# A two-layer hybrid trunk on eight cores: first-pass order, x in two queues, and a final norm on GpSimd

## What was changed

1. Start: x's first tile is issued on two queues (even chunks by SyncE, odd ones by ScalarE, which also loads the parameters). All eight weight loads follow x's first chunk; the nine extra ones follow chunk 3 of the second tile, whose chunks now have semaphores of their own.
2. The first pass's squares have a ring of twelve buffers of their own; the second tile's are spread between the first tile's products. The second tile's A products come ahead of its u; its first A pair is taken side by side, chunk by chunk of the norm. The diagonal blocks of the wide convolution, three builds in a row before, are spread between the GLU products.
3. First pass, mixing: the first C pair (cc, cx) and the short convolution's sums come ahead of the wide convolution, with a buffer `V0`; the product with cb stays behind. One of the window means moves behind the second SiLU.
4. Passes with samples: the C copies of the other tiles go ahead of the samples' root on ScalarE.
5. End: the final norm of the last pass's first tile goes to GpSimd, two instructions a chunk, with its root in SBUF; table loads of Ln are taken early at the second tile's norm and behind the last gate.
6. SyncE brings the second block of GLU rows back before it sends out the third.

```diff
 def first_steps():
...
+    out = [s for c in range(8) for s in sq(t_a, c) + sums(t_a, c)] + rest(t_a)
+    out += [("u", "", i, t_a) for i in range(2)] + [("a", "", 0, t_a)] + sq(t_b, 0, 1) + [("a", "", 1, t_a)] + sq(t_b, 2, 3, 4)
+    out += [("a", "", 2, t_a)] + sq(t_b, 5, 6, 7) + sums(t_b, *range(8)) + rest(t_b)
+    return out + [("a", "", j, t_b) for j in range(3)] + [("u", "", i, t_b) for i in range(2)]
...
+        self.XQ = [carve("R", [512], BF16, lo=sums + i * 1024) for i in range(12)]
...
+        self.V0 = carve("R", [10, 128], F32, lo=5 * SEGW * 2)
...
 def mix_order(self, n):
         if n == 0:
-            out[4:4] = [("c", 0, t) for t in tiles]
+            out[0:0] = [("c", 0, t) for t in tiles]
             out += [("ln", 0, None), ("silu", 0, None)]
         else:
-            out += [("c", 0, tiles[0]), ("ln", 0, None)] + [("c", 0, t) for t in tiles[1:]] + [("silu", 0, None)]
+            out += [("c", 0, tiles[0]), ("ln", 0, None)] + [("c", 0, t) for t in tiles[1:]]
+            out += ([("ln_s", 0, None)] if seg else []) + [("silu", 0, None)]
...
 # TensorE
+                if n == 0 and m == 0 and t is SEG_TILES[0][1]:
+                    side_by_side([ag, av], fresh_rows(t), t.w, range(8), "all")
+                    return
...
+            for t in tiles if n == 0 else []:
+                cc(0, t)
+                cx(0, t)
             for g in range(6):
-                if n == 0 and g == 4:
-                    for t in tiles:
-                        cc(0, t)
-                        cx(0, t)
                 conv(n, g)
...
 # ScalarE
+                if what == "ple" and m == 7 and t is SEG_TILES[1][-1]:
+                    warm(AF.Ln)
...
+        nc.scalar.dma_start(out=self.PRM[:], in_=self.prm).then_inc(*M.dma("prm_in"))
+        for c in range(1, 8, 2):
+            nc.scalar.dma_start(out=self.H[:, c, t.h0:t.h0 + t.w], in_=self.xt[:, c, t.h0:t.h0 + t.w]).then_inc(*M.dma("x_in%d_t0" % c))
...
 # VectorE, mixing
+            if n == 0:
+                for t in tiles:
+                    gated_x(n, 0, t)
+                conv_c_rows(n, l, seg, 0)
...
+            else:
+                conv_c_products(n, seg, 0)
...
-                    for j in range(3):
-                        build_diag(0, j)
+                    build_diag(0, 0)
+                if n == 0 and what == "a" and (m, t.li) in ((0, 0), (0, 1), (1, 1)):
+                    if t.li == 0:
+                        build_diag(0, 1)
+                    else:
+                        build_diag(0, 2, m)
...
 # GpSimd
-        load(0)
-        load(1)
-        pool.wait_ge("x_in7", 0)
-        for i in range(2, NSLOT):
+        pool.wait_ge("x_in0_t0")
+        for i in range(NSLOT):
             load(i)
         nc.gpsimd.dma_start(out=self.PW[:], in_=self.pw).then_inc(*M.dma("pw_in"))
-        pool.wait_ge("x_in_t1")
+        pool.wait_ge("x_in3_t1")
...
+        for what, kind, m, t in STEPS[LAST] + TAIL[LAST]:
+            if what == "fo" and kind == "fin" and t.li == 0:
+                pool.wait_ge("rs", kind, LAST, t.idx)
+                h = self.H[:, m, t.h0:t.h0 + t.w]
+                chained(nc.gpsimd.tensor_tensor(h, h, self.root(kind, LAST, t), op=ALU.mult))
+                nc.gpsimd.tensor_scalar(h, h, self.gain(kind, LAST, m), None, op0=ALU.mult
+                                        ).then_inc(*M.inc("fo_pool", kind, LAST, m, t.idx))
...
 # SyncE
-            for c in range(8):
+            for c in range(0, 8, 1 if t.idx else 2):
...
-        nc.sync.dma_start(out=self.PRM[:], in_=self.prm).then_inc(*M.dma("prm_in"))
+        load_x(SEG_TILES[0][0])
         nc.sync.dma_start(out=self.BKF[:], in_=self.blk).then_inc(*M.dma("blk_in"))
         nc.sync.dma_start(out=self.MSK[:], in_=self.msk).then_inc(*M.dma("blk_in"))
-        load_x(SEG_TILES[0][0])
-        sp.wait_ge("x_in7", 0)
         nc.sync.dma_start(out=self.WT, in_=self.wt[0]).then_inc(*M.dma("wt_in", 0))
         load_x(SEG_TILES[0][1])
...
             shuffle_in(n, 0)
+            shuffle_in(n, 1)
             shuffle_out(n, 2)
-            shuffle_in(n, 1)
             shuffle_in(n, 2)
```

More of the change, by code:

```diff
@@ L137, in first_steps, with sq, sums @@
     t_a, t_b = SEG_TILES[0]
-    def squares(t):
-        return [("sq", "nx", c, t) for c in range(8)]
+    def sq(t, *cs):
+        return [("sq", "nx", c, t) for c in cs]
+    def sums(t, *cs):
+        return [("sum", "nx", c, t) for c in cs]
     def rest(t):
[L143 to L148, removed]
+        return [("norm", "nx", 0, t)] + [("nm", "nx", c, t) for c in range(8)]
+    out = [s for c in range(8) for s in sq(t_a, c) + sums(t_a, c)] + rest(t_a)
+    out += [("u", "", i, t_a) for i in range(2)] + [("a", "", 0, t_a)] + sq(t_b, 0, 1) + [("a", "", 1, t_a)] + sq(t_b, 2, 3, 4)
+    out += [("a", "", 2, t_a)] + sq(t_b, 5, 6, 7) + sums(t_b, *range(8)) + rest(t_b)
+    return out + [("a", "", j, t_b) for j in range(3)] + [("u", "", i, t_b) for i in range(2)]
 def later_steps(n):
@@ L213, in h_label @@
     if n + 1 <= 1:
-        return ("x_in%d" % c, t.idx) if t.idx == 0 else ("x_in_t%d" % t.idx,)
+        return ("x_in%d_t%d" % (c, t.idx),) if t.idx < 2 else ("x_in_t%d" % t.idx,)
     return "h", "ple", n - 1, c, t.idx
@@ L349, in rings @@
     def rings(self):
-        self.sig_of, self.sq_of, self.fin_of = {}, {}, {}
+        self.sig_of, self.sq_of, self.fin_of, self.first_of = {}, {}, {}, {}
         def ring(of, size):
@@ L360, in ring @@
             return put
-        sig, sq, fin = ring(self.sig_of, 2), ring(self.sq_of, NSQ), ring(self.fin_of, 8)
+        sig, sq, fin, first = ring(self.sig_of, 2), ring(self.sq_of, NSQ), ring(self.fin_of, 8), ring(self.first_of, 12)
         for n, (l, seg) in enumerate(PASSES):
@@ L369, in rings @@
                 elif what == "sq":
-                    sq((kind, n - 1, m, t.idx), ("sum", kind, n - 1, m, t.idx))
+                    first((kind, n - 1, m, t.idx), ("sum", kind, n - 1, m, t.idx))
             for what, j, t in self.mix_order(n):
@@ L410, in u_rows, with v_rows @@
         return self.UTW[n == 0][0:2]
+    def v_rows(self, n, j):
+        return self.V0 if n == 0 and j == 0 else self.V
     def window_rows(self, n):
@@ L428, in root @@
     def root(self, kind, n, t):
-        if kind == "mlp":
+        if kind == "mlp" or kind == "fin" and t.li == 0:
             return self.RS[:, t.lo:t.lo + t.w]
@@ L507, in sums @@
             key = (kind, n, c, t.idx)
-            q = self.FQ[self.fin_of[key][0]] if kind == "fin" else self.SQ[self.sq_of[key][0]]
+            if n < 0:
+                q = self.XQ[self.first_of[key][0]]
+            else:
+                q = self.FQ[self.fin_of[key][0]] if kind == "fin" else self.SQ[self.sq_of[key][0]]
             nc.tensor.matmul(pb[:, 0:t.w], self.ONB[:], q[:, 0:t.w],
@@ L518, in mix_rows, with fresh_rows, rows @@
             return lambda k: self.N[:, k, t.lo:t.lo + t.w]
+        def fresh_rows(t):
+            def rows(k):
+                pe.wait_ge("n", "nx", -1, k, t.idx)
+                return self.N[:, k, t.lo:t.lo + t.w]
+            return rows
         def a_step(n, what, kind, m, t):
@@ L536, in a_step @@
                 elif m == 0:
[L537 to L541, removed]
+                    side_by_side(us, fresh_rows(t), t.w, range(8), "all")
             elif what == "gate":
@@ L778, in square @@
         def square(kind, n, c, t):
-            q = ring(*((self.FQ, self.fin_of) if kind == "fin" else (self.SQ, self.sq_of)), (kind, n, c, t.idx))
+            if n < 0:
+                q = ring(self.XQ, self.first_of, (kind, n, c, t.idx))
+            else:
+                q = ring(*((self.FQ, self.fin_of) if kind == "fin" else (self.SQ, self.sq_of)), (kind, n, c, t.idx))
             act.wait_ge(*h_label(kind, n, c, t))
@@ L806, in u_copy, with ln_root, ln_samples @@
             ins.then_inc(*M.inc("us", n, i, t.idx))
+        def ln_root(n, sfx, rstd):
+            act.wait_ge("var" + sfx, n)
+            nc.scalar.activation(rstd, rstd, AF.Ln, bias=self.CST[:, 0:1]).then_inc(*M.inc("lnvar" + sfx, n))
+            act.wait_ge("lnvar" + sfx, n)
+            nc.scalar.activation(rstd, rstd, AF.Exp, scale=-0.5).then_inc(*M.inc("rstd" + sfx, n))
         def ln(n, seg):
             warm(AF.Ln)
[L810 to L816, removed]
+            nc.scalar.activation(self.M2, psum("ln_s", n)[:, 0:128], AF.Square).then_inc(*M.inc("m2", n))
+            ln_root(n, "", self.RSTD)
+            if seg == 1:
+                nc.scalar.activation(self.LNS[:, 0, :], psum("ln_ss", n)[:, 0:16], AF.Square).then_inc(*M.inc("m2_s", n))
+            else:
+                warm(AF.Tanh)
+        def ln_samples(n):
+            ln_root(n, "_s", self.LNS[:, 1, :])
             warm(AF.Tanh)
@@ L856, in mixing @@
                     ln(n, seg)
+                elif what == "ln_s":
+                    ln_samples(n)
                 elif what == "silu":
@@ L883, in step @@
```

(73 more changed lines are left out.)

## The computation

```python
def trunk_layer(h, p_i, st_a, st_p, st_c, pos0, ...):
    n = rms_norm(h, g_mix)
    z = n @ w_in                                   # 1024 -> 2176
    a_v, a_g, u_b, c_b, c_c, c_x = split(z)        # 384, 384, 256, 384, 384, 384
    glu = a_v * sigmoid(a_g)
    ya = causal_depthwise_conv(concat(st_a, glu), conv_a_w) + conv_a_b      # width 31
    out_a = silu(layer_norm(ya, ln_a_g, ln_a_b))
    pooled = multiscale_pool(concat(st_p, u_b), pos0)   # means over 2, 4, 8, 16 positions, minus the token
    out_b = einsum("btgc,gcd->btgd", pooled, pool_w) * pool_scale
    out_c = c_b * causal_depthwise_conv(concat(st_c, c_c * c_x), conv_c_w)  # width 3
    h = h + concat([out_a, out_b, out_c]) @ w_out
    h = h + square(relu(rms_norm(h, g_mlp) @ w_up)) @ w_down                # 1024 -> 4096 -> 1024
    gate = sigmoid(rms_norm(h, g_ple) @ w_ple_gate)
    return h + gate * (p_i @ w_ple_proj)
# two layers, then a final rms_norm; the new states are returned too
```

## The kernel as it stood

| | before |
|---|---|
| time, median of 3 runs | 1558.1 us (1556.71 to 1670.47) |
| profiled execution: its own time | 1554.25 us |
| profiled execution: span of the slowest core (core 6) | 1553.2 us |
| spans of the eight cores | 1540.0 to 1553.2 us |
| TensorE busy | 1478.5 us (95%) |
| VectorE busy | 761.5 us (49%) |
| ScalarE busy | 571.9 us (37%) |
| GpSimd busy | 443.9 us (29%) |
| chain that ended last, by engine | PE 86%, DVE 5%, DMA 4%, issue 3%, ACT 1% |

### One profiled run, no edit

One profiled execution on the slowest core, in us unless ns is written; L12 is line 12 of the kernel. 1 busy time (PEld: TensorE's weight loads), 2 busy tenths in 40 slices (PEclk: granted clock), 3 DMA queues, 4 the chain that ended last, 5 costly groups with the idle time before them and its releaser, 6 DMA issues.

```text
span 1553.2 us, 25547 instructions; the slowest of 8 cores (1540.0 to 1553.2 us)
## 1 busy us (share of the span) xinstructions
PE 1478.5 (95%) x8696; PEld 840.4 (54%) x8770; DVE 761.5 (49%) x1318; ACT 571.9 (37%) x1135; POOL 443.9 (29%) x661
## 2 busy tenths in 40 slices
PE   4799999999899999999999999999998999999996
PEld 1354444445665666666565544444566566666654
DVE  4464433432876444372368444343187644433267
ACT  2355543002253653211235544300225365321045
POOL 1514351112612551111441625111161255111110
PEclk9899999999999999999999999999999999999998
DMA  8727554455536548435466455445553754553643
GB/s 174 132 60 173 78 92 70 88 80 88 103 57 98 78 69 150 70 57 94 72 104 115 72 83 90 73 85 80 89 104 64 93 78 68 87 84 81 124 109 111
DMA packets 116636, 142.74 MB, mean 92 GB/s; under 512 B 50496, under 2 KB 59616, under 8 KB 116448
## 3 DMA queue, kind: packets, MB, share of 16 engines
q0 software_dynamic: 59408, 106.08, 45.0%
q1 hardware_dynamic: 57104, 35.04, 8.3%
HBM read 232.13 MB, written 16.95 MB: 160 GB/s over the span
## 4 chain that ended last, share of the span: by engine, by line
PE 86%; DVE 5%; DMA 4%; issue 3%; ACT 1%; SPq 0%; DVEq 0%; POOL 0%; ACTq 0%; POOLq 0%
PE pb L471 49%; PE pb L696 28%; PE pb L484 5%; DMA R<-gd 2%; PE pb L509 1%; DMA WS<-w_in 1%; PE pb L554 1%; PE pb L569 1%; DMA H<-xt 1%; DVE H L929 1%; DVE RS L1089 1%; DVE RS L1090 0%; DVE R L1074 0%; DVE R L1100 0%; SPq L1377 0%
## 5 line engine op out<-in xcount | busy, mean ns | idle before, releaser
L471 PE MATMUL pb<-N,WS 128*128 128x384 bf16 (+2 forms) x3588 | 632.2, 337 | 14.6 <-DVE R L1100 7.2
L471 PEld LDWEIGHTS pb<-N,WS 128*128 128x128 bf16 x3616 | 354.6, 98 | 284.5 <-issue 20.1
L696 PE MATMUL pb<-R,WS 128*128 128x512 bf16 (+2 forms) x2540 | 457.7, 337 | 1.1
L696 PEld LDWEIGHTS pb<-R,WS 128*128 128x128 bf16 x2560 | 250.1, 98 | 196.9 <-issue 1.0
L1180 DVE TENSOR_SCALAR pb<-pb 128x512 f32<-128x512 f32 (+2 forms) x320 | 189.4, 596 | 257.5 <-PE pb L471 238.6
L781 ACT ACTIVATE SQ<-H 128x512 bf16<-128x512 f32 (+2 forms) x256 | 139.5, 547 | 446.7 <-DVE H L1187 390.5
L881 ACT ACTIVATE R<-pb 128x512 bf16<-128x512 f32 (+2 forms) x320 | 162.1, 514 | 211.6 <-DVE pb L1180 211.2
L471 PE MATMUL pb<-R,WS 128*128 128x512 bf16 (+2 forms) x1005 | 190.3, 339 | 4.1 <-ACT R L841 3.1
L1186 DVE TENSOR_TENSOR pb<-pb,RS 128x512 f32<-128x512 f32 (+2 forms) x80 | 47.6, 596 | 287.6 <-PE pb L696 287.4
L1255 POOL DMA_DIRECT2D WS<-w_down x128 | 67.7, 532 | 383.9 <-PE pb L696 285.9
L471 PEld LDWEIGHTS pb<-R,WS 128*128 128x128 bf16 x1016 | 99.6, 98 | 83.1 <-issue 6.6
(11 more groups left out here) (142 smaller groups left out, 1101.6 us busy)
## 6 DMA issues: line engine op xcount, KB each, us to landing
WS<-w_up POOLq DMA_DIRECT2D x128, 256.0 KB, 4.2
WS<-w_down POOLq DMA_DIRECT2D x128, 256.0 KB, 4.4
WS<-w_in POOLq DMA_DIRECT2D x59, 256.0 KB, 5.2
WS<-w_out POOLq DMA_DIRECT2D x32, 256.0 KB, 5.3
WS<-w_pg POOLq DMA_DIRECT2D x32, 256.0 KB, 4.4
H<-xt SPq DMA_DIRECT2D x16, 256.0 KB, 10.7
yt<-H SPq DMA_DIRECT2D x2, 2048.0 KB, 11.3
gd<-R SPq DMA_DIRECT2D x12, 256.0 KB, 2.9
```

The lines of the kernel that those rows point to most:

```text
L471: ins = nc.tensor.matmul(pb[:, 0:cols], self.slot(i)[:, k0 + k, :], rhs(k), start=(at == 0), stop=(at == len(order) - 1))
L696: ins = nc.tensor.matmul(pb[:, 0:t.w], self.slot(i)[:, k, :], self.HID[:, kq * 8 + k, t.lo:t.lo + t.w], start=(kq == 0 and k == 0), stop=( ...
```

## On the chip

Run time went down by 0.55%.

| | before | after |
|---|---|---|
| time, median of 7 runs | 1558.32 us | 1548.95 us |
| ratio, undisturbed runs | | 0.9945, 95% interval 0.9926 to 0.9963 |
| profiled execution: its own time | 1554.25 us | 1546.01 us |
| profiled execution: span of the slowest core | 1553.2 us (core 6) | 1545.0 us (core 7) |
| spans of the eight cores | 1540.0 to 1553.2 us | 1533.4 to 1545.0 us |

The kernel became faster by 0.55%, 8.6 us of 1558.3; the interval says 5.8 to 11.5 us. The forecast was 18 us. Executions in which the cores of one die ran at a lower clock (1630 to 1820 us: three of the seven before, none of the seven after, one each in two of the experiments) stay out of every ratio here.

The account below looks back on a forecast made before the run. The prediction took TensorE, busy 95% of the span, to bound the kernel. Its terms, 5 + 2 + 5 + 3 + 1 + 2 + 2 = 20 us, were cut to 18, giving 1540 us, range 1530 to 1551.

Parts of the forecast that it names:

- The step that failed: First pass, about 105 to 124 us: the first short convolution leaves VectorE's stretch; 3 of TensorE's 4.7 us idle counted.
- the first tile's products: Start of the first pass: they end about 5 us earlier with the weights issued behind x's first chunk.
- the second norm's gap: First pass: squares taken ahead, beside the first tile's products, shorten this gap by about 2 us.
- the round trip of the GLU rows: First pass, through DRAM: holds the chain 4.78 us, about 6 with steps around it; some 10 us of matmuls cover it: 5 us.
- The end: Behind the last gate: eight other final chunks go to GpSimd and one 1.28 us table load is taken early: 2 us.
- ScalarE's copies of the C products: Mixing stages with samples: these copies go ahead of the samples' norm, 1 us in each of two passes.
- The way it could have ended slower: Start and end: eight weights at once delay x's first tile, GpSimd's final products slow VectorE's; gains eaten, 1562 us.
- The clock: TensorE's granted clock: fewer gaps may also keep it up, 1 us.

## Looking back

### Why the direction was right and the gain less than half of the forecast

**The main cause.** The change won 11.4 us ahead of the wide convolution of the first pass and handed most of it back inside that stage, at whose end 4.2 us were left. The first short convolution's sums, three VectorE instructions and the copies ahead of them, now stand in VectorE's list ahead of the wide convolution's first eviction (the move of a finished sum out of PSUM). TensorE does what needs no eviction, then waits 6.27 us, and the matmuls behind run at the lower clock (0.50 granted): eight took 2.04 instead of 1.11 us. With these sums alone put back behind the LayerNorm there was no such wait, the first pass's first down product (the first matmul of the product that ends its MLP) started at 249.8 us instead of 258.1, and the ratio to the kernel before was 0.9848 instead of 0.9945.

**The step that failed** is the one on that short convolution. The forecast said that it "leaves VectorE's stretch" at 105 to 124 us and counted 3 us for it, with no price at the place where it goes. Both halves were wrong:

- The price in front: 6.27 us of TensorE's wait. The three steps alone would have cost 3.3: with GpSimd's window sums left out they took 3.3 us instead of 6.2, and TensorE's wait was 3.32. Work moved ahead in VectorE's list delays the evictions behind it that TensorE's next sums need: the first one started at 72.80 us, right behind the third step, and at 66.98 us with the sums put back.
- The gain behind: before, VectorE did these sums while ScalarE worked through the first SiLU (3.2 us of scaling and 1.06 of Tanh), so they were largely hidden there; ScalarE's second Tanh waited only 1.17 us for VectorE. From the LayerNorm's variance to the second gate of the SiLU the slowest core took 15.73 us before (93.66 to 109.39 us), 15.66 after (87.86 to 103.52), and 15.15 with the sums put back. What was taken from VectorE turned into its wait for ScalarE, 2.3 us ahead of the first gate and 2.9 ahead of the second.

In place of 3 us gained, this placement cost 8.3 us at the first down product.

**What was not priced at all:** the window mean that moved behind the second gate, 1.85 us from 104.66 us on, in the chain that ends with the out product. Moved into VectorE's wait for ScalarE it gave 1.2 us at the first down product.

**What was right.** The forecast had 5 us for the first tile's products, 2 us for the second norm's gap and 5 us for the round trip of the GLU rows, 12 us in sum up to the start of the wide convolution. The traces show 11.4 us. The first tile's products end 5.2 us earlier (the second tile's sums of squares start at 37.6 us instead of 42.8), the norm between them and the second tile's first product takes 4.5 us instead of 8.0, and 2.7 us more are won up to the convolution. The transfers of the round trip are gone from the chain of waits; before, TensorE also waited for them inside the convolution, up to 2.7 us by core, and with the sums put back the lead grew to 12.0 us by the convolution's end. With x in one queue and the weights behind it, as before, the second tile's first product started 5.5 us later again, so most of its 8.7 us came from the loads.

The end was forecast at 2 us and gave 1.9 us on the median core from the last pass's first down product (176.4 to 174.5 us).

ScalarE's copies of the C products, moved ahead of the samples' norm, were forecast at 1 us in each of two passes. From the end of the wide convolution to the first gate product behind the mixing stage each gave 2 us on the median core (42.4 to 40.4 us in the second pass, 42.9 to 40.8 in the last). In the second pass the convolution took it back: its length went from 11.9 to 14.3 us, as TensorE waited in it for GLU rows on their way back from DRAM, 0 to 6.5 us by core before and 0.3 to 6.6 after (on the slowest core 3.69 and 6.20). So from the convolution's start to that gate product the last pass gave 1.9 us (51.9 to 50.0) and the second nothing that can be told (54.5 to 54.7). What made that wait longer, the new order of SyncE's transfers or the spread between cores, was not tested. No run undid the end or the C copies alone either: that these gains come from the parts named is read from the traces, not tested.

**The check on the sum.** Without the short convolution's 3 us the forecast's terms make 17 us. With that part put back, the median core of the profiled execution ended 14.4 us earlier than before (1547.4 to 1533.0 us). By whole time the gain was 1.52% (1.13 to 1.92%), 24 us of 1558.3 (18 to 30), but from three executions. The two lie on either side of 17, so the other terms were about right in sum, and which way they erred stays open. That the measured time still lies inside the stated range, near its upper end, is luck as far as this term goes: nothing in the forecast allowed for a loss there.

**The way it could have ended slower.** The forecast feared that eight weights at once with x would delay x's first tile. The first product started at 21.0 us instead of 20.7, and at 21.5 to 22.2 in three other kernels with the same start: 0.3 to 1.5 us. It also feared that GpSimd's final products slow VectorE's at the end: one group of VectorE's instructions there did take 640 instead of 442 ns, but the end as a whole got shorter.

**The clock** was counted at 1 us of gain from fewer gaps. From 40 to 60 us the granted clock rose from 0.83 to 0.91. From 60 to 80 it fell from 1.00 to 0.83 because of the new wait; with the sums put back it was 1.00 there. From 100 to 130 it stayed at 0.94.

### What to carry to other kernels

Work moved ahead on one engine is paid where it lands: look at what that engine evicts or releases next, and price the wait of the engine behind it, at the lower clock too. Work taken out of a stretch is a gain only if the engine was the one waited for there; here it had worked in the shadow of ScalarE, and the same time from one event to the next, before and after (15.73 and 15.66 us), shows it. An early milestone can be 11 us ahead and the end of its stage only 4 us, so a sum of savings should be carried to the stage's last wait before it is believed.

### What the runs showed of the hardware

VectorE and GpSimd hold each other up when both work on SBUF. GpSimd's timeline in the changed kernel, core 7, and VectorE's at the same time:

```profile
65.87 1.40 POOL L1362 TENSOR_TENSOR R<-R 128x516 f32<-128x516 f32 x1
67.41 2.16 POOL L1363 TENSOR_TENSOR R<-R 64x1024 f32<-64x1024 f32 x1
69.61 1.93 POOL L1364 COPY R<-R 64x1024 f32<-64x1024 f32 x1
```

```profile
66.23 1.58 DVE L1133 TENSOR_SCALAR RS<-R,PRM 128x1024 f32<-128x1024 f32 x1
67.93 2.72 DVE L1134 SCALAR_TENSOR_TENSOR RS<-R,PRM,RS 128x1024 f32<-128x1024 f32 x1
70.77 1.86 DVE L1135 SCALAR_TENSOR_TENSOR RS<-R,PRM,RS 128x1024 f32<-128x1024 f32 x1
```

Each VectorE instruction starts inside one of GpSimd's and ends 0.5 to 1.1 us behind that one's end: at 67.81 behind 67.27, at 70.65 behind 69.57, at 72.63 behind 71.54. That is 0.2 us less than it takes alone (0.75, 1.28, 1.28 us), as if it waited for the end and then ran. GpSimd waited too: its copy took 1.93 us here, from 69.61 us on, and ended 0.9 us behind VectorE's second step (70.65). In the kernel before, with VectorE idle beside it, it took 1.03 us:

```profile
69.56 1.03 POOL L1301 COPY R<-R 64x1024 f32<-64x1024 f32 x1
```

The evictions from PSUM kept their 0.69 us while GpSimd added at 82 to 84 us. The Trainium skill's page "SBUF — State Buffer", section "SBUF: two separate sides", says that the two engines share a pair of SBUF ports as an exclusive lock, held for a whole instruction, against VectorE instructions in a two-port mode, or with two SBUF inputs where GpSimd's instruction reads SBUF. This trace agrees, down to the ends of the instructions: lines 1134 and 1135 have two inputs in SBUF, and GpSimd's three read it. Whether line 1133, with one input, ran in such a mode no run here shows; that it is slowed beside GpSimd and not without it (1.58 and 0.75 us) is shown.

The same shows at the end of the kernel, where GpSimd now does the first tile's final norm. Instructions by form from 1500 us on, before (first fence) and after (line engine op, shapes, count, busy us, mean ns, idle before):

```profile
L1111 DVE SCALAR_TENSOR_TENSOR H<-R,H 128x272 f32<-128x272 f32 x8 | 3.5, 442 | 0.8
```

```profile
L1158 DVE SCALAR_TENSOR_TENSOR H<-R,H 128x272 f32<-128x272 f32 x8 | 5.1, 640 | 0.8
```

The gate's last addition, with both inputs in SBUF, went from 442 to 640 ns; 1.6 us of VectorE's time in sum. So the eight final products taken off VectorE were not free either. How much of it lies on the way to the end was not tested.

Not every instruction of GpSimd held it up. GpSimd's two lines of a chunk, and VectorE's addition beside each of them, core 7:

```profile
1522.55 1.24 POOL L1434 TENSOR_SCALAR H<-H,PRM 128x384 f32<-128x384 f32 x1 [0.17 <-POOL H L1433]
1523.76 1.00 POOL L1433 TENSOR_TENSOR H<-H,RS 128x384 f32<-128x384 f32 x1
```

```profile
1523.13 0.44 DVE L1158 SCALAR_TENSOR_TENSOR H<-R,H 128x272 f32<-128x272 f32 x1
1524.02 1.04 DVE L1158 SCALAR_TENSOR_TENSOR H<-R,H 128x272 f32<-128x272 f32 x1
```

On the eight cores, all 32 additions of 272 columns that start inside a tensor_tensor of GpSimd end about 0.3 us behind that one's end and take 0.48 to 1.05 us. But 24 that start inside its tensor_scalar, some 0.66 us before that ends, keep their 0.44 us, although it reads SBUF too. So a lock held for the whole instruction does not describe the tensor_scalar, and here the measurement decides.
